# Moving the weight cast to ScalarE and the modulation product to the end of a step

## The chip, the cores and the metric

The kernel runs on one core of a Trainium2 chip. The metric is device time in microseconds, the median of several executions. The engines are TensorE (PE in the profile, with its weight loads as PEld), VectorE (DVE), ScalarE (ACT), GpSimd (POOL) and SyncE (SP). Each runs its own instruction stream in order and they meet at semaphores; ACT and SP also issue the transfers that matter here.

## What is computed

The reference is one hybrid attention layer with a product-key expert layer (PEER), followed by two conditioned transformer layers on the same 256 tokens of width 1024. Two parts of it matter here. The expert layer gives each token 8 x 16 of 16384 single-neuron experts:

```python
def peer_ffn(h, w_q, sub1, sub2, u, v):
    ...
    def step(args):
        x_c, e_c, g_c = args
        a = jnp.einsum('cd,ced->ce', x_c, u[e_c])
        w = jax.nn.gelu(a.astype(jnp.float32), approximate=False).astype(x_c.dtype) * g_c
        return jnp.einsum('ce,ced->cd', w, v[e_c])
```

and the second block's layers are modulated by a vector that depends on the condition alone, so that it can be computed at any time before:

```python
cond = jax.nn.silu(c)
for l in range(DEPTH_2):
    mod = (cond @ w_ada[l] + b_ada[l]).reshape(b, 6, d)
```

## The kernel before

The expert layer is computed densely. The 16384 experts form 128 blocks of 128; for each block the kernel multiplies all 256 tokens with the block of `u` (the act slot, into `bank[i % 2]`), applies gelu, multiplies by a dense gate `G[:, i, :]` that is zero where a token did not choose an expert, and multiplies with the block of `v` (the sum slot, accumulated in banks 4 to 7). A block is called an expert below, as in the code.

All weights come as slots of 128 x 1024 floats (512 KB) through a ring of six, loaded by SP; a slot is loaded again once PE has begun the slot behind it. Matmuls run in a rounded 32-bit format, so every operand is split in a high part, which is the operand rounded, and a low part, which is the rest, and each product takes three matmuls (`passes`, lines 745, 748 and 751). The weights are split on the chip, a half slot (128x512) at a time: ACT writes `part_hi` (`split_half`, line 1175), DVE subtracts it from the ring into `part_lo` (`rest_of_slot`, line 1748), and PE waits for `lo_ready`. Four halves of each part are kept, and ACT may write a half once PE has begun the half three ahead of it (`half_begun`).

The first 48 experts have their act slots and then their sum slots done in stages of their own. The main expert stage does the other 80, with PE going act slot, sum slot, act slot, and so on. Its steps for 78 of these are written in loops of six. In a step DVE and ACT treat one sum slot (the first slot of the step) and one act slot (the second). Their order in the first 12 turns, 72 steps, is, before the change:

- ACT: `fetch_ada` (issue the 512 KB block of the modulation weights into `roots`, line 1215, once the product before has released it through `ada_used`), two high halves of the first slot, `gelu` of the expert (line 1167), two high halves of the second slot.
- DVE: two low halves of the first slot, `modulation` (line 1775: wait for the block, multiply by the condition and add up along the row; the sum goes to a column of `ada_col`), two low halves of the second slot, `weigh` (line 1762: gelu times gate into `wgt2`; then the cast to `w_hi`, line 1755; then `w_lo`, line 1757).

There is one buffer for the modulation block. After six products the columns are copied away (line 1780). The last turn of six steps has no modulation. SP's queue issues the ring loads (line 490) and PE reads `w_hi` and `w_lo` of an expert in its sum slot, after `w_ready`.

Of the kernel before, what the change touches and what calls it, by code (L numbers as in the profile page):

```python
# [12 lines left out]
ALU = mybir.AluOpType  # L13
ACT = mybir.ActivationFunctionType
# [22 lines left out]
AHEAD = 48  # L37
# [7 lines left out]
S_PEER = S_PQ + PEER_Q  # L45
# [137 lines left out]
def build(nc, stream, consts, early, vecs, x_in, mem_in, keys_in, pos_in, cond_in, sel_in, ada_in, out):  # L183
    with ExitStack() as ctx:
        def sb(name, shape, dt=F32):
            return ctx.enter_context(nc.sbuf_tensor(name, shape, dt))

        def sem(name):
            return ctx.enter_context(nc.semaphore(name))
# [22 lines left out]
        w_hi = sb("w_hi", [P, 2, S], F32R)  # L212
        w_lo = sb("w_lo", [P, 2, S], F32R)
        roots = sb("roots", [P, 2, 512])
        root, rstd = roots[:, 0, :], roots[:, 1, :]
        act2 = sb("act2", [P, 2, S])
        wgt2 = sb("wgt2", [P, 2, S])
# [62 lines left out]
        G = arena[:, :].rearrange("p (i t) -> p i t", i=NKEY)  # L280
# [129 lines left out]
        a_full = sem("expert_act_full")  # L410
        gelu_done = sem("gelu_done")
        w_ready = sem("expert_weight_ready")
        y_step = sem("expert_sum_step")
        y_taken = sem("sums_taken")
        turn_ready = sem("angles_ready")
# [114 lines left out]
        def _(pe):  # L530
# [70 lines left out]
            def scores(a):  # L601
                qt, kt, _, full, _, h = heads1[a]
                if a >= 2:
                    pe.wait_ge(score_read, a - 1)
                b, p0 = bank[2 + a % 2], (h % 2) * HD
                for q, keys, col in (((0, S, 0), (1, S, 256)) if full else ((0, P, 0), (1, S, P))):
                    m = pe.matmul(b[:, col:col + keys], qk[p0:p0 + HD, qt, q * P:(q + 1) * P],
                                  qk[p0:p0 + HD, kt, 0:keys], start=True, stop=True)
                m.then_inc(score_full, 1)
# [438 lines left out]
        def _(act):  # L1048
# [76 lines left out]
            for a in range(16 + 2):  # L1125
                if a in (3, 7, 13):
                    t, v, width = {3: (T_V, v_dil, 384), 7: (T_MEM_V, v_mem, 256), 13: (T_VM, v_moba, 384)}[a]
# [35 lines left out]
            def gelu(i, more, dst=None):  # L1163
                act.wait_ge(a_full, more + (i + 1))
                if i >= AHEAD + 2:
                    act.wait_ge(w_ready, more + (i - 1))
                act.activation(act2[:, i % 2, :] if dst is None else dst, bank[i % 2][:, 0:S], ACT.Gelu)\
                    .then_inc(gelu_done, 1)
# [9 lines left out]
            def split_slot(n, k, uses, before):  # L1178
                for h in (2 * k, 2 * k + 1):
                    split_half(n, h, uses, before)  # L1180

            def high_parts(k, turns, slots=12):
                split_slot(S_PEER + k, k, turns * (slots // RING), turns * (2 * slots))
# [28 lines left out]
            def fetch_ada(n, more):  # L1212

                act.wait_ge(ada_used, more + (n + 1))
                act.dma_start(ada_w, ada_in[more + (ADA_EARLY + n)]).then_inc(ada_loaded, 16)
# [3 lines left out]
            with act.Fori(1, AHEAD // 12) as it:  # L1219
                for k in range(12):  # L1220
                    high_parts(AHEAD + k, it)
            k0 = 2 * AHEAD
            high_parts(k0, 0)
            high_parts(k0 + 1, 0)
            gelu(AHEAD, 0)
            high_parts(k0 + 2, 0)
            gelu(AHEAD + 1, 0)
            high_parts(k0 + 3, 0)
            turns = (NLAYER * ADA - ADA_EARLY) // 6
            with act.Fori(0, turns) as it:  # L1230
                for r in range(6):
                    fetch_ada(r, it * 6)
                    high_parts(k0 + 2 * r + 4, it)
                    gelu(AHEAD + 2 + r, it * 6)
                    high_parts(k0 + 2 * r + 5, it)
            with act.Fori(turns, (NKEY - AHEAD - 2) // 6) as it:
                for r in range(6):
                    high_parts(k0 + 2 * r + 4, it)
                    gelu(AHEAD + 2 + r, it * 6)
                    high_parts(k0 + 2 * r + 5, it)  # L1240


            def square_chunk(c, at):
# [239 lines left out]
        def _(v):  # L1483
# [132 lines left out]
            for k in range(2):  # L1616
                r = tab[:, k, :]
# [126 lines left out]
            def rest_of_slot(n, k, before):  # L1744

                for h in (2 * k, 2 * k + 1):
                    v.wait_ge(hi_ready, before + (h + 1))
                    v.tensor_tensor(part_lo[:, h % 4, :], ring[:, n % RING, (h % 2) * 512:(h % 2 + 1) * 512],  # L1748
                                    part_hi[:, h % 4, :], ALU.subtract).then_inc(lo_ready, 1)

            def low_parts(k, turns):
                rest_of_slot(S_PEER + k, k, turns * 24)

            def split_weights(src, i):
                v.tensor_copy(w_hi[:, i % 2, :], src)
                v.drain()
                v.tensor_tensor(w_lo[:, i % 2, :], src, w_hi[:, i % 2, :], ALU.subtract).then_inc(w_ready, 1)

            def weigh(i, more, gi):
                v.wait_ge(gelu_done, more + (i + 2))  # L1760
                v.wait_ge(y_step, more + (i - 1))
                v.tensor_tensor(wgt2[:, i % 2, :], act2[:, i % 2, :], gi, ALU.mult)
                v.drain()  # L1763
                split_weights(wgt2[:, i % 2, :], i)

            def weigh_ahead(i, it):

# [4 lines left out]
            def modulation(r, more):  # L1772

                v.wait_ge(ada_loaded, more * 16 + (r + 1) * 16)
                v.tensor_tensor_reduce(ada_w, ada_w, cond[:, :], 1.0, 0.0, ALU.mult, ALU.add,  # L1775
                                       ada_col[:, r % 6:r % 6 + 1]).then_inc(ada_used, 1)

            def keep_modulation(at):
                v.drain()
                v.tensor_copy(mod[:, :, :].rearrange("p a b -> p (a b)")[:, bass.ds(at, 6)], ada_col[:, :])  # L1780
                v.drain()
# [10 lines left out]
            k0 = 2 * AHEAD  # L1792
            low_parts(k0, 0)
            low_parts(k0 + 1, 0)
            weigh(AHEAD, 0, G[:, AHEAD, :])
            low_parts(k0 + 2, 0)
            low_parts(k0 + 3, 0)
            weigh(AHEAD + 1, 0, G[:, AHEAD + 1, :])
            turns = (NLAYER * ADA - ADA_EARLY) // 6
            with v.Fori(0, turns) as it:  # L1800
                for r in range(6):
                    low_parts(k0 + 2 * r + 4, it)
                    modulation(r, it * 6)
                    low_parts(k0 + 2 * r + 5, it)
                    weigh(AHEAD + r + 2, it * 6, G[:, bass.ds(it * 6 + AHEAD + r + 2, 1), :].rearrange("p a b -> p (a b)"))
                keep_modulation(it * 6 + ADA_EARLY)
            with v.Fori(turns, (NKEY - AHEAD - 2) // 6) as it:
                for r in range(6):
                    low_parts(k0 + 2 * r + 4, it)
                    low_parts(k0 + 2 * r + 5, it)  # L1810
                    weigh(AHEAD + r + 2, it * 6, G[:, bass.ds(it * 6 + AHEAD + r + 2, 1), :].rearrange("p a b -> p (a b)"))

            for l in range(NLAYER):
                vl = V_LAYER + l * VL_COLS
# [417 lines left out]
```

## Time and profile before

| | |
|---|---|
| median of 3 runs | 2209.64 us (2201.34 to 2211.24) |
| profiled execution | 2212.43 us |
| its span, first to last instruction | 2210.6 us |
| PE, weight loads | 2064.1 us (93%), 1924.6 us (87%) |
| DVE | 1504.5 us (68%) |
| ACT | 1017.4 us (46%) |
| granted TensorE clock, mean | 0.985 of full speed |
| DMA | 376 MB, mean 170 GB/s |

The profile is of one execution. Busy time counts an engine's instructions; an engine's idle time is put down to what ended it, which the profile infers from semaphores. An operation's length runs into the next one of its engine by some tenths of a microsecond, so where operations follow each other the distance of their starts is the better price. PE's matmuls overlap too, so a gap of PE is longer than its idle time shows.

### The profile page before, as it was taken

Reading aid. Unit: us, or ns where it says so; the run is one execution under the profiler, and the core shown is the slowest. Engines: PE = TensorE matmul, PEld = TensorE weight load, DVE = VectorE, ACT = ScalarE, POOL = GpSimd, SP = SyncE. Lnnn points to the kernel's source line nnn. Section 1 sums busy time; section 2 is a strip of 40 time slices with the busy share of each in tenths; the row PEclk is TensorE's granted clock in tenths of the full one; section 3 lists DMA queues with packets and bytes.
Section 4 is the critical chain, followed back from the end, with each engine's and each line's share of the span. In section 5 each row is a group of like instructions: output and inputs, shape, how many; then the busy total and the mean of one; then the engine's idle time right before and its main releaser. Section 6 shows DMA issues by size and latency. Waiting matters only on the chain.

```text
span 2210.6 us, 45642 instructions
## 1 busy us (share of the span) xinstructions
PE 2064.1 (93%) x15190; PEld 1924.6 (87%) x15190; DVE 1504.5 (68%) x3431; ACT 1017.4 (46%) x2008; POOL 256.6 (12%) x294
## 2 busy tenths in 40 slices
PE   8999999767999999999998999989998999999998
PEld 7758888756999999999998888879997889888998
DVE  5754598498777777877766467766666547776665
ACT  3331366423444444444445455544444555654444
POOL 0000299895000000000000000000000000000000
PEclk9989999999999999999999999999999999999999
DMA  7334554201557777887854543335554453344553
GB/s 298 115 115 143 219 163 162 94 0 58 182 184 241 259 260 256 271 254 256 262 178 135 173 153 113 129 120 181 187 183 134 154 181 113 100 158 138 188 181 114
DMA packets 103256, 376.06 MB, mean 170 GB/s; under 512 B 11472, under 2 KB 11744, under 8 KB 102880
## 3 DMA queue, kind: packets, MB, share of 16 engines
q1 hardware_dynamic: 88992, 323.86, 44.1%
q10 hardware_dynamic: 14144, 50.72, 6.9%
q8 instruction: 60, 0.98, 0.2%
q14 instruction: 60, 0.49, 0.1%
HBM read 373.47 MB, written 1.05 MB: 169 GB/s over the span
## 4 chain that ended last, share of the span: by engine, by line
PE 56%; issue 17%; DMA 11%; POOL 7%; DVE 4%; DVEq 3%; ACT 1%; ACTq 0%; POOLq 0%; PEldq 0%
PE bank L745 16%; PE bank L751 15%; PE bank L748 15%; DMA roots<-ada_dram 11%; POOL one_hots L1467 5%; POOL part_lo L1456 2%; DVEq L2027 1%; PE bank L927 1%; PE bank L883 1%; PE bank L965 1%; DVEq L1763 1%; PE bank L847 1%; PE bank L853 1%; PE bank L850 1%; DVE arena L2028 1%
## 5 line engine op out<-in xcount | busy, mean ns | idle before, releaser
L1175 ACT ACTIVATE part_hi<-ring 128x512 fp32r<-128x512 f32 x1080 | 663.3, 627 | 524.7 <-PE bank L748 434.3
L745 PE MATMUL bank<-u_hi,part_hi 128*128 128x256 f32 (+1 forms) x2496 | 726.4, 291 | 52.3 <-DVE u_lo L1836 18.3
L751 PE MATMUL bank<-u_hi,part_lo 128*128 128x256 f32 (+1 forms) x2496 | 706.5, 283 | 0.0
L748 PE MATMUL bank<-u_lo,part_hi 128*128 128x256 f32 (+1 forms) x2496 | 704.6, 282 | 0.0
L1748 DVE TENSOR_TENSOR part_lo<-ring,part_hi 128x512 fp32r<-128x512 f32 x672 | 450.1, 689 | 202.8 <-ACT part_hi L1175 193.5
L745 PEld LDWEIGHTS bank<-u_hi,part_hi 128*128 128x128 f32 (+1 forms) x2496 | 473.3, 190 | 69.9 <-issue 24.3
L751 PEld LDWEIGHTS bank<-u_hi,part_lo 128*128 128x128 f32 (+1 forms) x2496 | 477.5, 191 | 0.5
L748 PEld LDWEIGHTS bank<-u_lo,part_hi 128*128 128x128 f32 (+1 forms) x2496 | 475.0, 190 | 1.8 <-issue 0.5
L745 PE MATMUL bank<-w_hi,part_hi 128*128 128x256 f32 x1376 | 390.6, 284 | 2.7 <-DVE part_lo L1748 1.7
L748 PE MATMUL bank<-w_lo,part_hi 128*128 128x256 f32 x1376 | 388.9, 283 | 0.0
L751 PE MATMUL bank<-w_hi,part_lo 128*128 128x256 f32 x1376 | 388.7, 282 | 0.0
L1862 DVE TENSOR_TENSOR part_lo<-ring,part_hi 128x512 fp32r<-128x512 f32 (+1 forms) x312 | 211.7, 685 | 121.6 <-ACT part_hi L1175 111.5
L745 PEld LDWEIGHTS bank<-w_hi,part_hi 128*128 128x128 f32 x1376 | 262.8, 191 | 5.3 <-DVE part_lo L1748 3.4
L748 PEld LDWEIGHTS bank<-w_lo,part_hi 128*128 128x128 f32 x1376 | 263.2, 191 | 0.2 <-issue 0.2
L751 PEld LDWEIGHTS bank<-w_hi,part_lo 128*128 128x128 f32 x1376 | 263.1, 191 | 0.0
L1456 POOL TENSOR_TENSOR part_lo<-ring,part_hi 128x512 fp32r<-128x512 f32 x96 | 141.2, 1498 | 271.5 <-ACT part_hi L1175 268.6
L1775 DVE CUSTOM_DVE_ANT_0 roots<-roots,cond 128x1024 f32<-128x1024 f32 x72 | 88.2, 1225 | 73.9 <-DMA roots<-ada_dram 73.8
L1479 POOL MEMSET arena<- 1x2048 f32 x2 | 3.6, 1798 | 1143.8 <-DVE xT L1822 626.5
L1052 ACT ACTIVATE arena<-bank 128x256 f32<-128x256 f32 (+2 forms) x136 | 55.8, 417 | 142.7 <-PE bank L550 90.7
L550 PE MATMUL bank<-uT,ring 128*128 128x256 f32 x480 | 106.6, 383 | 6.2 <-DVE uT L1485 6.2
L1467 POOL TENSOR_SCALAR one_hots<-cst,roots 128x128 f32<-128x128 f32 x192 | 111.6, 612 | 4.7 <-PEq L791 4.2
L799 PE MATMUL bank<-one_hots 128*128 128x128 f32 x512 | 73.7, 288 | 40.4 <-POOL one_hots L1467 40.4
(266 smaller groups left out, 2500.3 us busy)
## 6 DMA issues: line engine op xcount, KB each, us to landing
ring<-stream_dram SPq DMA_DIRECT2D x606, 512.0 KB, 3.3
roots<-ada_dram ACTq DMA_DIRECT2D x72, 512.0 KB, 4.5
arena<-ada_dram ACTq DMA_DIRECT2D x24, 512.0 KB, 8.4
xT<-x_dram SPq DMA_DIRECT2D x4, 256.0 KB, 5.2
arena<-mem_dram SPq DMA_DIRECT2D x1, 1024.0 KB, 9.7
arena<-keys_dram SPq DMA_DIRECT2D x1, 1024.0 KB, 5.2
out_dram<-uT SPq DMA_DIRECT2D x2, 512.0 KB, 2.6
cst<-consts_dram SPq DMA_DIRECT2D x1, 841.0 KB, 14.4
```

The source lines that it names most:

```text
L550: m = pe.matmul(b[0:width, 0:S], w[:, c * width:(c + 1) * width], src[:, c, :], start=c == 0, stop=c == kc - 1)
L745: m = pe.matmul(o, hi, u(cc), start=first, stop=False, **flags)
L748: m = pe.matmul(o, hi, l(cc), start=False, stop=False, **flags)
L751: m = pe.matmul(o, lo, u(cc), start=False, stop=last, **flags)
L799: m = pe.matmul(bank[q][:, t * P:(t + 1) * P], hot_j[:, x, :], hot_i[:, x, :], start=True, stop=True)
L1052: return act.activation(dst, src, func, scale=scale, bias=bias).then_inc(tile_out, 1)
L1175: act.activation(part_hi[:, h % 4, 0:width], ring[:, n % RING, (h % 2) * width:(h % 2 + 1) * width], ACT.Copy).then_inc(hi_ready, 1)
L1456: pool.tensor_tensor(part_lo[:, h % 4, :], ring[:, n % RING, (h % 2) * 512:(h % 2 + 1) * 512], part_hi[:, h % 4, :], ALU.subtract).then_in ...
L1467: m = pool.tensor_scalar(hot_j[:, q * 4 + t, :], cst[:, C_IOTA:C_IOTA + P], pickT[:, 1, it * 8 + q * 4 + t:it * 8 + q * 4 + t + 1], None, ...
L1748: v.tensor_tensor(part_lo[:, h % 4, :], ring[:, n % RING, (h % 2) * 512:(h % 2 + 1) * 512], part_hi[:, h % 4, :], ALU.subtract).then_inc(l ...
L1775: v.tensor_tensor_reduce(ada_w, ada_w, cond[:, :], 1.0, 0.0, ALU.mult, ALU.add, ada_col[:, r % 6:r % 6 + 1]).then_inc(ada_used, 1)
L1862: v.tensor_tensor(part_lo[:, h % 4, 0:w], ring[:, slot_of_half(h) % RING, (h % 2) * w:(h % 2 + 1) * w], part_hi[:, h % 4, 0:w], ALU.subtra ...
```

## The change

ScalarE takes the cast to `w_hi` from VectorE. Two semaphores are added: `weighted` tells ACT that `wgt2` is there, `whi_ready` tells DVE that `w_hi` is. On ACT the cast stands between the two high halves of the second slot and takes over the wait for `y_step`. On DVE the weighting moves between the two slots' low parts, the low weight behind the second slot's, and the modulation product, which stood between the slots, comes last in the step. The two steps ahead of the loops and the last turn are changed in the same way.

```diff
@@ scalar
+            def high_weight(i, more):
+                act.wait_ge(weighted, more + (i - AHEAD + 1))
+                act.wait_ge(y_step, more + (i - 1))
+                act.activation(w_hi[:, i % 2, :], wgt2[:, i % 2, :], ACT.Copy).then_inc(whi_ready, 1)
+
+            def slot_and_weight(k, turns, i, more):
+                split_half(S_PEER + k, 2 * k, turns * 2, turns * 24)
+                high_weight(i, more)
+                split_half(S_PEER + k, 2 * k + 1, turns * 2, turns * 24)
...
             with act.Fori(0, turns) as it:
                 for r in range(6):
                     fetch_ada(r, it * 6)
                     high_parts(k0 + 2 * r + 4, it)
                     gelu(AHEAD + 2 + r, it * 6)
-                    high_parts(k0 + 2 * r + 5, it)
+                    slot_and_weight(k0 + 2 * r + 5, it, AHEAD + 2 + r, it * 6)
...
@@ vector
             def weigh(i, more, gi):
                 v.wait_ge(gelu_done, more + (i + 2))
-                v.wait_ge(y_step, more + (i - 1))
-                v.tensor_tensor(wgt2[:, i % 2, :], act2[:, i % 2, :], gi, ALU.mult)
-                v.drain()
-                split_weights(wgt2[:, i % 2, :], i)
+                v.tensor_tensor(wgt2[:, i % 2, :], act2[:, i % 2, :], gi, ALU.mult).then_inc(weighted, 1)
+
+            def low_weight(i, more):
+                v.wait_ge(whi_ready, more + (i - AHEAD + 1))
+                v.tensor_tensor(w_lo[:, i % 2, :], wgt2[:, i % 2, :], w_hi[:, i % 2, :], ALU.subtract)\
+                    .then_inc(w_ready, 1)
...
             with v.Fori(0, turns) as it:
                 for r in range(6):
                     low_parts(k0 + 2 * r + 4, it)
+                    weigh(AHEAD + r + 2, it * 6, G[:, bass.ds(it * 6 + AHEAD + r + 2, 1), :].rearrange("p a b -> p (a b)"))
+                    low_parts(k0 + 2 * r + 5, it)
+                    low_weight(AHEAD + r + 2, it * 6)
                     modulation(r, it * 6)
-                    low_parts(k0 + 2 * r + 5, it)
-                    weigh(AHEAD + r + 2, it * 6, G[:, bass.ds(it * 6 + AHEAD + r + 2, 1), :].rearrange("p a b -> p (a b)"))
                 keep_modulation(it * 6 + ADA_EARLY)
```

## Rows read from the trace of the kernel before

**Rows 1.** The page: PE's busy time and share; the chain by line.

```profile
PE 2064.1 (93%) x15190; PEld 1924.6 (87%) x15190; DVE 1504.5 (68%) x3431; ACT 1017.4 (46%) x2008; POOL 256.6 (12%) x294
...
PE bank L745 16%; PE bank L751 15%; PE bank L748 15%; DMA roots<-ada_dram 11%; POOL one_hots L1467 5%; POOL part_lo L1456 2%; DVEq L2027 1%; PE bank L927 1%; PE bank L883 1%; PE bank L965 1%; DVEq L1763 1%; PE bank L847 1%; PE bank L853 1%; PE bank L850 1%; DVE arena L2028 1%
```

**Rows 2.** View by stretches: length, busy us per engine, clock, DMA share.

```profile
690.00:1110.00 420.00, 406.04 (x3338) 399.74 (x3337) 329.08 (x637) 184.54 (x349) 0.00 (x0) 1.00 0.80 260
1120.00:1150.00 30.00, 29.99 (x252) 29.99 (x253) 18.69 (x37) 14.65 (x28) 0.00 (x0) 1.00 0.54 176
```

**Rows 3.** Timeline, ACT: first and last of five gelus without modulation; columns: start, length.

```profile
1126.02 0.38 ACT L1167 ACTIVATE act<-bank 128x256 f32<-128x256 f32 x1 [1.90 <-PE bank L751]
...
1148.79 0.38 ACT L1167 ACTIVATE act<-bank 128x256 f32<-128x256 f32 x1 [1.90 <-PE bank L751]
```

**Rows 4.** View of lines 1775 and 1215: durations (ns), first and last start; landings.

```profile
L1775 DVE CUSTOM_DVE_ANT_0 roots<-roots,cond x72: 1217/1226/1228, 683.2 to 1115.0; 128x1024 f32<-128x1024 f32 x72
...
DMA to landing us min/median/max: 3.3/4.5/6.4
```

**Rows 5.** Waits from 675 to 1115 us: total us, times, longest.

```profile
DVE roots L1775 <- DMA roots<-ada_dram: 73.8, 62, 3.0
ACT part_hi L1175 <- DVE ada_col L1775: 68.6, 44, 3.3
...
PEld bank L745 <- DVE part_lo L1748: 19.9, 30, 2.0
```

**Rows 6.** Timeline, DVE: one step from its product on.

```profile
835.53 1.23 DVE L1775 CUSTOM_DVE_ANT_0 roots<-roots,cond 128x1024 f32<-128x1024 f32 x1 [0.94 <-DMA roots<-ada_dram]
...
836.68 1.29 DVE L1748 TENSOR_TENSOR part_lo<-ring,part_hi 128x512 fp32r<-128x512 f32 x2
837.88 0.42 DVE L1762 TENSOR_TENSOR wgt<-act,arena 128x256 f32<-128x256 f32 x1
...
838.75 0.42 DVE L1757 TENSOR_TENSOR w_lo<-wgt,w_hi 128x256 fp32r<-128x256 f32 x1
839.09 1.29 DVE L1748 TENSOR_TENSOR part_lo<-ring,part_hi 128x512 fp32r<-128x512 f32 x2
```

**Rows 7.** Timeline, ACT: the fetch behind that product, and the high parts behind the fetch.

```profile
836.93 0.34 ACTq L1215 DMA_DIRECT2D roots<-ada_dram  x1
837.40 1.25 ACT L1175 ACTIVATE part_hi<-ring 128x512 fp32r<-128x512 f32 x2 [0.98 <-DVE ada_col L1775]
```

**Rows 8.** The cast (grouped by line, 680 to 1115 us); ACT's squares of one size (timeline).

```profile
L1755 DVE CAST w_hi<-wgt 128x256 fp32r<-128x256 f32 x72 | 21.2, 295 | 5.3
...
1155.91 2.74 ACT L1245 ACTIVATE sq<-xT 128x256 f32<-128x256 f32 x8 [1.02 <-DVE xT L1822]
```

**Rows 9.** Timeline, ACT and DVE: a high half, and the low half that waited for it.

```profile
684.39 0.62 ACT L1175 ACTIVATE part_hi<-ring 128x512 fp32r<-128x512 f32 x1
...
685.05 1.29 DVE L1748 TENSOR_TENSOR part_lo<-ring,part_hi 128x512 fp32r<-128x512 f32 x2 [0.62 <-ACT part_hi L1175]
```

**Rows 10.** Timeline: ring load, fetch, product; first and last of 16 such triples.

```profile
695.68 0.33 SPq L490 DMA_DIRECT2D ring<-stream_dram  x1
...
696.86 0.34 ACTq L1215 DMA_DIRECT2D roots<-ada_dram  x1
...
702.82 1.23 DVE L1775 CUSTOM_DVE_ANT_0 roots<-roots,cond 128x1024 f32<-128x1024 f32 x1 [2.52 <-DMA roots<-ada_dram]
...
1089.73 0.33 SPq L490 DMA_DIRECT2D ring<-stream_dram  x1
...
1091.02 0.34 ACTq L1215 DMA_DIRECT2D roots<-ada_dram  x1
...
1095.91 1.23 DVE L1775 CUSTOM_DVE_ANT_0 roots<-roots,cond 128x1024 f32<-128x1024 f32 x1 [1.44 <-DMA roots<-ada_dram]
```

**Rows 11.** Timeline: PE begins the last act slot with modulation; the ring load behind it.

```profile
1116.85 0.39 PE L745 MATMUL bank<-u_hi,part_hi 128*128 128x256 f32 x1 [1.38 <-DVE part_lo L1748]
...
1117.41 0.33 SPq L490 DMA_DIRECT2D ring<-stream_dram  x1
```

More of the change, by code:

```diff
@@ L412, in build @@
         w_ready = sem("expert_weight_ready")
+        weighted = sem("expert_weighted")
+        whi_ready = sem("expert_weight_high_ready")
         y_step = sem("expert_sum_step")
@@ L1225, in _ @@
             gelu(AHEAD, 0)
-            high_parts(k0 + 2, 0)
+            slot_and_weight(k0 + 2, 0, AHEAD, 0)
             gelu(AHEAD + 1, 0)
-            high_parts(k0 + 3, 0)
+            slot_and_weight(k0 + 3, 0, AHEAD + 1, 0)
             turns = (NLAYER * ADA - ADA_EARLY) // 6
@@ L1239, in _ @@
                     gelu(AHEAD + 2 + r, it * 6)
-                    high_parts(k0 + 2 * r + 5, it)
+                    slot_and_weight(k0 + 2 * r + 5, it, AHEAD + 2 + r, it * 6)
             def square_chunk(c, at):
@@ L1796, in _ @@
             low_parts(k0 + 2, 0)
+            low_weight(AHEAD, 0)
+            weigh(AHEAD + 1, 0, G[:, AHEAD + 1, :])
             low_parts(k0 + 3, 0)
-            weigh(AHEAD + 1, 0, G[:, AHEAD + 1, :])
+            low_weight(AHEAD + 1, 0)
             turns = (NLAYER * ADA - ADA_EARLY) // 6
@@ L1809, in _ @@
                     low_parts(k0 + 2 * r + 4, it)
+                    weigh(AHEAD + r + 2, it * 6, G[:, bass.ds(it * 6 + AHEAD + r + 2, 1), :].rearrange("p a b -> p (a b)"))
                     low_parts(k0 + 2 * r + 5, it)
-                    weigh(AHEAD + r + 2, it * 6, G[:, bass.ds(it * 6 + AHEAD + r + 2, 1), :].rearrange("p a b -> p (a b)"))
+                    low_weight(AHEAD + r + 2, it * 6)
             for l in range(NLAYER):
```

## The prediction

> **What bounds the kernel now.** I read the page's busy shares and its chain first, then the stage the change touches. PE is busy for 93% of the span, so most of the kernel is matrix work; but the chain names a transfer, `roots<-ada_dram`, for 11% of it [rows 1], some 240 us, and that transfer belongs to the edited stage. The view by stretches shows the stage from both sides: from 690 to 1110 us PE has 406 us of work in 420 and DMA is 80% busy; from 1120 to 1150 us the same expert code without the modulation keeps PE full and DMA at 54% [rows 2]. There an expert takes (1148.79 - 1126.02)/4 = 5.69 us between activations [rows 3]. With modulation, 72 products start from 683.2 to 1115.0 us, one per 431.8/71 = 6.08 us [rows 4]. The edited stage thus loses 0.39 us per expert, 28 us in all; no edit there can win more.
>
> The waits say what holds it: DVE waits 73.8 us for the ada block (62 times), ACT's high parts 68.6 us behind the product's end, and PE's weight loads 19.9 us for low parts [rows 5]. It is a loop. The product starts at 835.53, the next fetch is issued at 836.93: 1.40 us [rows 6, 7]. I went through all 71 steps, and every one shows 1.40 (+/-0.01): the fetch always waits for the product. So the period is 1.40 us plus the time from fetch to next product, 4.68 us on average, which is about the landing time (3.3 to 6.4 us, median 4.5 [rows 4]).
>
> **The change part by part.** *Cast.* 80 casts of 128x256 leave DVE, 295 ns each [rows 8], with a drain. DVE is busy 329 of 420 us [rows 2], so it gains idle time only, unless it stands on a loop. ACT gets 80 copies of that size. None is in the trace; the nearest is line 1245, same size, SBUF to SBUF: eight in 2.74 us, 0.34 us each [rows 8]. Bounds: 0.30 us (DVE's cast) and 0.42 us (the weighting product's length [rows 6]); I take 0.34. ACT has room (185 of 420 us [rows 2]); what matters is where the copy stands. No edit touches POOL. SP's ring loads are issued by PE's progress, so they move with it.
>
> *The new waits.* The copy waits for the weighting product on DVE; behind it in ACT's queue stand the second slot's second high half and the next fetch. The wait for `y_step` moves along; the sum it asks for ended a slot earlier, nothing. The low weight on DVE waits for the copy, which is over before the low half ahead of it: nothing.
>
> *The product moved last.* The transfer loop stays: `fetch_ada` is still first in ACT's step and still waits for the product before it. But that product now stands at the end of DVE's step, and ACT issues the next step's high parts only behind the fetch. Before, a whole slot of low parts followed the product, already cast, and kept PE fed. Now DVE can do nothing until ACT has passed the fetch and cast a half. That closes a second loop, through all of DVE's step. From the start of one product:
>
> - to the fetch, 1.40 us; fetch to the first high half, 837.40 - 836.93 = 0.47 [rows 6, 7]: 1.87
> - that half, 0.62, and hand-over to DVE, 685.05 - 684.39 - 0.62 = 0.04 [rows 9]: 2.53
> - two low halves to the weighting, 837.88 - 836.68 = 1.20, and the weighting, 0.42 [rows 6]: 4.15
> - hand-over to ACT. Not shown by itself; between 0.04 (the other direction [rows 9]) and 0.17 (the 1.40 less the product's 1.23 [rows 6, 7], register work included). I take 0.04: 4.19
> - the copy, 0.34: 4.53; the second slot's second high half, 0.62, and hand-over 0.04: 5.19
> - its low half, half of 1.20, to the low weight: 5.79; low weight to the next operation, 839.09 - 838.75 = 0.34 [rows 6]: **6.13**.
>
> The first low half of the second slot fits beside the copy, the activation beside the first low parts. With the two bounds the loop is 6.09 to 6.34 us. It is as long as the whole period now, and the landing does not go away: each step takes the longer of 6.13 and 1.40 + landing. So early landings no longer make up for late ones.
>
> *How long the landings will be.* PE starts the first slot's matmuls when its low half is done, near 2.53 + 0.69 + 0.1 = 3.3 us into the loop, and the second slot 2.85 us on. Ring loads follow 0.56 us behind (a slot begun at 1116.85, its load issued at 1117.41 [rows 11]), so one is issued about 1 us ahead of each fetch and the next about 2.4 behind. In the trace 16 of the 72 fetches have a ring load 0.7 to 1.35 us ahead; the first runs from 696.86 to 702.82, the last from 1091.02 to 1095.91 [rows 10]. Their mean is 4.79 us. With each sum 1.40 + gap below 6.13 lifted to it, the mean period is 6.31 us; with all 72 it is 6.34.
>
> *Edges.* The first product comes later: the second slot's first half starts at 684.39 [rows 9], then copy and second half, low half and low weight put it near 686.9, against 683.2 [rows 4]: +3.7. At the other end PE began the last second slot at 1116.85 [rows 11], 1.9 us behind the last product, so the next slot could begin 2.85 later, 4.75 behind it; afterwards it begins 2.9 behind it, as nothing but the last product and the copy of the six columns stands ahead. Sum 3.7 - 1.85 = +1.8 us.
>
> **Sum.** 71 x (6.31 - 6.08) + 1.8 = 16.3 + 1.8 = +18 us. Against the profiled execution's 2212.4 us (span 2210.6 and 1.8 around it): 2230. That execution lies 2.8 us above the median of the runs shown, so the forecast for the median is **2228 us**, +0.8%.
>
> **The rivals.** *A, the loop alone (no change).* The landings shorten until the new loop covers them: a period of 6.13, 71 x 0.05 + 1.8 = +5 us: 2215. For it: the ring loads will be better spaced, and the six fetches with more than 2.5 us of quiet behind them average 4.45 us. Against: 28 of 72 landings are too late for it. The Trainium skill (DMA: Bandwidth & Descriptors, Anatomy of one DMA) fits 2.0 us plus bytes over 436 GB/s for one transfer on the gpsimd path; for 512 KB that is an estimate of 3.2 us, by which this rival would be the forecast. The trace does not agree in this stage: median 4.5 us [rows 4], with DMA 80% busy.
>
> *B, PE becomes the bound (faster).* Both slots' low parts now stand ahead of the landing wait, so PE's 19.9 us behind low parts could vanish, and the period would be 5.69: 71 x -0.39 + 1.8 = -26 us: 2184. It decides if the new loop comes below 5.7 us and landings below 4.3. The loop would have to be 0.43 shorter than summed, more than the copy and its hand-over together; and ACT would have to pass a fetch it now waits for 44 times [rows 5].
>
> *C, much slower.* Late landings and the loop add up instead of overlapping: a late product delays ACT's high parts, PE starves, ring loads bunch up and delay the next landing. The seven fetches with a load 0.7 to 1.2 us ahead average 5.0 us; with the loop at 6.34 each step would be near 6.6: 71 x 0.52 + 1.8 = +39 us: 2249, and beyond if it builds up.
>
> *That it does nothing:* the code path is the only one in the stage; the likeliest way to see no change is A.
>
> **How the numbers follow.** Within 0.5% is about what a measurement of this kernel can tell from no change: 2199 to 2221. Chances: forecast 0.60 (2221 to 2245), A 0.28, B 0.06, C 0.06. Faster 0.06, same 0.28, slower 0.66. The range leaves out B and the far end of C: from 2206, a little under A with the loop at its lower bound (6.09, +2 us, 2212), to 2250.
>
> **What would show it.** Right: the products still 1.40 us ahead of every fetch; ACT's wait for the product's end grown from 68.6 us to well over 150, in nearly every step; DVE idle ahead of the first low half of each step, about 1.3 us, released by ACT's high part; DVE's wait for the ada block down from 73.8 to some 15 us; products 6.2 to 6.5 us apart, hardly any under 6.1; PE waiting at the first matmul of the summing slot (`w_hi`) where now it is that of the other slot. Wrong: products 5.7 apart and PE without gaps (B); spacing even at 6.1 with no wait for the block (A). The step I trust least is the landing time, then the copy with its hand-overs.

## The result and the profile after

| | before | after |
|---|---|---|
| median | 2209.74 us of 4 runs (2201.34 to 2211.24) | 2225.40 us of 4 runs (2223.75 to 2226.42) |
| profiled execution, its span | 2212.43 us, 2210.6 us | 2226.42 us, 2224.6 us |
| period of the products, (last start - first start)/71 | 6.08 us | 6.23 us |
| one block, issue to landing (min, median, max) | 3.3, 4.5, 6.4 us | 4.0, 4.7, 5.4 us |

The ratio is 1.0078 [1.0052, 1.0104]: slower by 15.7 us, where +18 us was forecast.

First the page of the kernel after: busy times, the chain by line and PE's group of first matmuls in the summing slot (busy, mean ns, idle time before them and what ended it).

```profile
PE 2078.7 (93%) x15190; PEld 1930.7 (87%) x15190; DVE 1484.3 (67%) x3351; ACT 1043.3 (47%) x2088; POOL 256.6 (12%) x294
...
PE bank L747 15%; PE bank L753 15%; PE bank L750 15%; POOL one_hots L1480 5%; DMA roots<-ada_dram 4%; ACT part_hi L1177 3%; POOL part_lo L1469 2%; DVE roots L1790 2%; DVE part_lo L1761 1%; DVEq L2046 1%; PE bank L929 1%; PE bank L885 1%; PE bank L967 1%; ACTq L1217 1%; DVE wgt L1774 1%
...
L747 PE MATMUL bank<-w_hi,part_hi 128*128 128x256 f32 x1376 | 397.1, 289 | 19.8 <-DVE part_lo L1761 16.9
```

Against [rows 1] the transfer's share of the chain has fallen from 11% to 4%, and links of DVE and ACT (the product, the low half, the high half, the fetch, the weighting) have come in. PE's wait now stands at the first matmuls of the summing slot. In the kernel before (675 to 1115 us) these waited for 1.7 us in total, and the first matmuls of the act slot for 12.2.

The view of the product's and the fetch's lines and the view by stretches:

```profile
L1790 DVE CUSTOM_DVE_ANT_0 roots<-roots,cond x72: 1215/1224/1227, 690.0 to 1132.3; 128x1024 f32<-128x1024 f32 x72
...
DMA to landing us min/median/max: 4.0/4.7/5.4
```

```profile
700.00:1120.00 420.00, 402.00 (x3238) 388.34 (x3238) 303.04 (x552) 200.70 (x405) 0.00 (x0) 1.00 0.77 253
```

72 products start in 442.3 us instead of 431.8 [rows 4]. PE does less in the same time (402 of 420 us, where [rows 2] has 406) at the same granted clock, 1.00: the stage lost time to waits, not to slower matmuls.

The waits from 675 to 1130 us (us in total, times, longest):

```profile
DVE part_lo L1761 <- ACT part_hi L1177: 120.4, 147, 1.4
ACT part_hi L1177 <- DVE ada_col L1790: 115.6, 40, 3.6
ACT part_hi L1177 <- PE bank L750: 96.4, 34, 3.5
PEld bank L747 <- DVE part_lo L1761: 34.2, 72, 1.1
...
DVE roots L1790 <- DMA roots<-ada_dram: 2.4, 7, 0.7
```

Against [rows 5]: DVE's wait for the block has gone from 73.8 to 2.4 us, and ACT's wait ahead of the first high half from 68.6 to 115.6 + 96.4 = 212 us. The second of these two lines names PE, but it is the same wait: the timelines show one such gap of about 3 us per step, each with a fetch in it, nearly always 0.47 or 0.54 us before the high half. A wait for several semaphores is put down to the one that the profile saw last. Some such waits were there before too: counted alike in both kernels, as the idle time of ACT's first operation behind each fetch, it is 82 us in 66 of the 72 steps before and 210 us in all 72 after.

One step on the timelines of DVE, ACT, SP and PE (start, length, operation, idle before):

```profile
844.81 1.22 DVE L1790 CUSTOM_DVE_ANT_0 roots<-roots,cond 128x1024 f32<-128x1024 f32 x1
...
847.34 1.30 DVE L1761 TENSOR_TENSOR part_lo<-ring,part_hi 128x512 fp32r<-128x512 f32 x2 [1.30 <-ACT part_hi L1177]
848.56 0.42 DVE L1774 TENSOR_TENSOR wgt<-act,arena 128x256 f32<-128x256 f32 x1
...
849.98 0.69 DVE L1761 TENSOR_TENSOR part_lo<-ring,part_hi 128x512 fp32r<-128x512 f32 x1 [0.40 <-ACT part_hi L1177]
850.59 0.42 DVE L1778 TENSOR_TENSOR w_lo<-wgt,w_hi 128x256 fp32r<-128x256 f32 x1
851.03 1.23 DVE L1790 CUSTOM_DVE_ANT_0 roots<-roots,cond 128x1024 f32<-128x1024 f32 x1
...
846.21 0.34 ACTq L1217 DMA_DIRECT2D roots<-ada_dram  x1
846.68 1.15 ACT L1177 ACTIVATE part_hi<-ring 128x512 fp32r<-128x512 f32 x2 [2.84 <-DVE ada_col L1790]
...
849.01 0.42 ACT L1229 ACTIVATE w_hi<-wgt 128x256 fp32r<-128x256 f32 x1 [0.19 <-DVE wgt L1774]
849.33 0.61 ACT L1177 ACTIVATE part_hi<-ring 128x512 fp32r<-128x512 f32 x1
...
845.35 0.33 SPq L492 DMA_DIRECT2D ring<-stream_dram  x1
...
848.65 0.33 SPq L492 DMA_DIRECT2D ring<-stream_dram  x1
...
848.09 0.39 PE L747 MATMUL bank<-w_hi,part_hi 128*128 128x256 f32 x1 [0.21 <-DVE part_lo L1761]
```

This is the second loop, row by row. Product 844.81, fetch 846.21 (1.40, as in all 71 steps), high half 846.68 (0.47), low half 847.34 (0.66), weighting 848.56 (1.22), copy 849.01 (0.45), second high half 849.33 (0.32), low half 849.98 (0.65), low weight 850.59 (0.61). From there to the next product it is 0.33 where the block has landed, 6.11 us in all; here it is 0.44, as the block was a little late. The shortest steps of the trace are 6.10 us.

**Where the 14.0 us between the profiled executions lie.** The first and the last activation of the stage bound it, in the timelines of ACT, before and then after:

```profile
675.51 0.39 ACT L1167 ACTIVATE act<-bank 128x256 f32<-128x256 f32 x1 [1.90 <-PE bank L751]
```

```profile
677.98 0.39 ACT L1169 ACTIVATE act<-bank 128x256 f32<-128x256 f32 x1 [1.90 <-PE bank L753]
...
1163.83 0.38 ACT L1169 ACTIVATE act<-bank 128x256 f32<-128x256 f32 x1 [1.90 <-PE bank L753]
```

With 1148.79 of [rows 3], the stage has grown from 473.28 to 485.85 us, by 12.6: 442.3 - 431.8 = 10.5 in the steps and 2.1 at the edges. 2.5 us lie ahead of the stage, in a part that the change does not touch, and -1.0 behind it.

### The profile page after: what moved, and what is told of

The parts are those of the page before. It is cut to its first block, busy times and chain, and to the rows that moved or that the text cites. A ratio compares the mean times of both kernels' runs of the same rounds, so it can differ in the third digit from the quotient of the medians.

```text
span 2224.6 us, 45578 instructions
## 1 busy us (share of the span) xinstructions
PE 2078.7 (93%) x15190; PEld 1930.7 (87%) x15190; DVE 1484.3 (67%) x3351; ACT 1043.3 (47%) x2088; POOL 256.6 (12%) x294
## 4 chain that ended last, share of the span: by engine, by line
PE 54%; issue 20%; DVE 7%; POOL 7%; DMA 4%; ACT 4%; DVEq 2%; ACTq 1%; POOLq 0%; PEldq 0%
PE bank L747 15%; PE bank L753 15%; PE bank L750 15%; POOL one_hots L1480 5%; DMA roots<-ada_dram 4%; ACT part_hi L1177 3%; POOL part_lo L1469 2%; DVE roots L1790 2%; DVE part_lo L1761 1%; DVEq L2046 1%; PE bank L929 1%; PE bank L885 1%; PE bank L967 1%; ACTq L1217 1%; DVE wgt L1774 1%
## 5 line engine op out<-in xcount | busy, mean ns | idle before, releaser
L1761 DVE TENSOR_TENSOR part_lo<-ring,part_hi 128x512 fp32r<-128x512 f32 x672 | 458.0, 691 | 305.8 <-ACT part_hi L1177 297.1
L747 PE MATMUL bank<-w_hi,part_hi 128*128 128x256 f32 x1376 | 397.1, 289 | 19.8 <-DVE part_lo L1761 16.9
L1054 ACT ACTIVATE arena<-bank 128x256 f32<-128x256 f32 (+2 forms) x136 | 55.8, 417 | 143.7 <-PE bank L552 96.4
L552 PEld LDWEIGHTS bank<-uT,ring 128*128 128x128 f32 x480 | 93.1, 194 | 22.3 <-issue 9.3
```

Source lines behind the costliest of these rows:

```text
L552: m = pe.matmul(b[0:width, 0:S], w[:, c * width:(c + 1) * width], src[:, c, :], start=c == 0, stop=c == kc - 1)
L747: m = pe.matmul(o, hi, u(cc), start=first, stop=False, **flags)
L1054: return act.activation(dst, src, func, scale=scale, bias=bias).then_inc(tile_out, 1)
```

## The experiments

Every kernel was compared with the kernel before on the same chip; "period" is (last product start - first)/71 of its profile.

### The changed kernel once more

> The changed kernel as it is, to stand beside the other runs of this call and beside the half-block run: ratio to before 1.005 to 1.010, products 6.2 to 6.25 us apart.

Measured: 2225.40 against 2211.13 us, 1.0070 [1.0057, 1.0084]. The product's line and its wait for the block in this second profile:

```profile
L1790 DVE CUSTOM_DVE_ANT_0 roots<-roots,cond x72: 1218/1225/1229, 684.3 to 1130.0; 128x1024 f32<-128x1024 f32 x72
```

```profile
DVE roots L1790 <- DMA roots<-ada_dram: 5.9, 16, 0.9
```

The period is 445.7/71 = 6.277 us, so what the trace tells of a period here is good to some 0.05 us. The stage is 489.3 us long in this profile (first activation at 672.32, last at 1161.66), 16.1 more than before, where the first profile has 12.6.

### The product last, and nothing else

```diff
                     low_parts(k0 + 2 * r + 4, it)
-                    modulation(r, it * 6)
                     low_parts(k0 + 2 * r + 5, it)
                     weigh(AHEAD + r + 2, it * 6, ...)
+                    modulation(r, it * 6)
```

> The kernel before with one edit: the modulation product moved to the end of DVE's step; the cast stays on DVE. Loop theory (the product at the end makes ACT's fetch, and with it the next high parts, wait for DVE's whole step): from product to product 2.53 us to the first low half, then two low pairs of 1.20, weighting 0.50, cast 0.37, low weight 0.34, together 6.14 us, as long as the loop of the changed kernel; so some 12 to 16 us over before, ratio 1.005 to 1.008, products 6.1 to 6.3 us apart. Copy theory (the cast on ACT and its hand-overs are the cost): ratio 1.000.

Measured: 2235.82 against 2213.11 us, 1.0101 [1.0081, 1.0121]. The product's line, its wait for the block and DVE's timeline of this kernel:

```profile
L1775 DVE CUSTOM_DVE_ANT_0 roots<-roots,cond x72: 1216/1219/1227, 687.2 to 1139.1; 128x1024 f32<-128x1024 f32 x72
```

```profile
DVE roots L1775 <- DMA roots<-ada_dram: 0.5, 2, 0.2
```

```profile
846.32 1.22 DVE L1775 CUSTOM_DVE_ANT_0 roots<-roots,cond 128x1024 f32<-128x1024 f32 x1
...
848.85 2.65 DVE L1748 TENSOR_TENSOR part_lo<-ring,part_hi 128x512 fp32r<-128x512 f32 x4 [1.30 <-ACT part_hi L1175]
851.41 0.42 DVE L1762 TENSOR_TENSOR wgt<-act,arena 128x256 f32<-128x256 f32 x1
...
852.62 1.22 DVE L1775 CUSTOM_DVE_ANT_0 roots<-roots,cond 128x1024 f32<-128x1024 f32 x1
```

The move alone does the damage, and more than expected (1.005 to 1.008): the period is 6.365 us. The loop is the same up to the first low half (2.53 us); then come four low halves (2.56), the weighting, the cast and the low weight (1.21), 6.30 in this step. DVE hardly waits for a block any more (0.5 us), so this is the loop without landings. The cast on ACT shortens that loop: 6.365 against 6.23 and 6.28 in the two profiles of the changed kernel, 6 to 10 us over 71 steps. In the medians this does not stand out, since the intervals of the two ratios overlap.

### The cast on ScalarE with the product between the slots, twice

Both forms start from the kernel after and put the product back between the slots' low parts, the first behind the weighting, the second ahead of it.

```diff
                     weigh(AHEAD + r + 2, it * 6, ...)
+                    modulation(r, it * 6)
                     low_parts(k0 + 2 * r + 5, it)
                     low_weight(AHEAD + r + 2, it * 6)
-                    modulation(r, it * 6)
```

> The changed kernel with one edit: the modulation product back between the slots, behind the weighting; the cast stays on ACT. Loop theory: the second loop is gone, the fetch loop of before decides again, 1.40 us plus a landing of 4.6 to 4.7: products 6.0 to 6.1 us apart, ratio to before 0.997 to 1.001. Copy theory: the cast on ACT costs as in the changed kernel, ratio near 1.006 to 1.008.

Measured for the first form: 2241.15 against 2213.11 us, 1.0122 [1.0099, 1.0145], a period of 6.52 us: missed. The waits from 675 to 1130 us, a weighting with the product behind it on DVE, and the fetch of that product's block:

```profile
DVE wgt L1774 <- ACT act L1169: 105.3, 71, 3.1
```

```profile
832.82 0.42 DVE L1774 TENSOR_TENSOR wgt<-act,arena 128x256 f32<-128x256 f32 x1 [1.58 <-ACT act L1169]
833.16 1.22 DVE L1790 CUSTOM_DVE_ANT_0 roots<-roots,cond 128x1024 f32<-128x1024 f32 x1
...
828.66 0.34 ACTq L1217 DMA_DIRECT2D roots<-ada_dram  x1
```

The weighting waits for its activation in nearly every step, and the product queues behind it. Here the block had landed at 832.08, 3.4 us behind its fetch, and the product starts 1.08 us later. It is so in 30 of the 71 steps, by 1.0 us on average; in the other 41 the product still starts as its block lands. Over all steps the product starts 0.45 us behind the landing, where it was 0.07 in the kernel before: 0.38 of the 0.44 us by which the period has grown. So PE's act slot and the activation came to stand in the transfer's loop. The second form takes them out again:

```diff
                     low_parts(k0 + 2 * r + 4, it)
+                    modulation(r, it * 6)
                     weigh(AHEAD + r + 2, it * 6, ...)
                     low_parts(k0 + 2 * r + 5, it)
                     low_weight(AHEAD + r + 2, it * 6)
-                    modulation(r, it * 6)
```

> The changed kernel with the product back between the slots, this time ahead of the weighting (first slot's low parts, product, weighting, second slot's low parts, low weight); the cast stays on ACT. In the run that had the weighting ahead of the product, DVE waited 105 us for gelu ahead of the weighting, so that gelu, and with it PE's act slot, stood in the fetch loop. If that was the cause of its 1.2%, this order takes gelu out of the fetch loop: products 6.0 to 6.15 us apart, ratio 0.996 to 1.002. If the cast on ACT costs by itself, it stays slower: ratio 1.006 to 1.012.

Measured: 2230.23 against 2209.67 us, 1.0091 [1.0065, 1.0116], a period of 6.31 us: better than the first form, but not the time of before that was expected. ACT's timeline and the product ahead of it on DVE:

```profile
844.26 1.22 DVE L1790 CUSTOM_DVE_ANT_0 roots<-roots,cond 128x1024 f32<-128x1024 f32 x1 [1.34 <-DMA roots<-ada_dram]
...
845.86 0.42 ACT L1229 ACTIVATE w_hi<-wgt 128x256 fp32r<-128x256 f32 x1 [1.49 <-DVE wgt L1774]
846.11 0.34 ACTq L1217 DMA_DIRECT2D roots<-ada_dram  x1
```

Now the weighting stands behind the product, the copy waits for the weighting, and the next fetch stands behind the copy in ACT's queue: product to fetch takes 1.85 us here and 2.00 on average, instead of 1.40. That 0.60 is more than the 0.22 by which the period exceeds before's; the rest of the period, 4.31 us, was shorter than before's 4.68. A part of the 0.22 goes with PE's clock: in the stage four stretches of 3.4 us, each right behind a PE gap of 1.9 to 3.0 us, ran at the lower of its two levels (granted clock 0.50, 1.2 GHz), where the kernel before has one. At half speed the three more are worth at most an estimated 5 us of the 16. The measured ratio also lies where the expectation put a cast that costs by itself; against that speaks the next experiment, which has the same cast and no loss. In both places tried, the early weighting gets in the way of the fetch or of the product. A cast on ACT with everything else left as before, weighting behind the second slot included, was not tried.

### The fetch behind the first slot's high parts

```diff
-                    fetch_ada(r, it * 6)
                     high_parts(k0 + 2 * r + 4, it)
+                    fetch_ada(r, it * 6)
                     gelu(AHEAD + 2 + r, it * 6)
```

> The changed kernel with one edit: ACT issues the fetch behind the two high halves of the first slot instead of ahead of them. Loop theory: DVE finds the next high halves ready when the product ends; DVE's own work needs some 4.8 us per step, so the step falls back to the fetch loop, 1.40 + landing, 5.9 to 6.1 us: ratio to before 0.993 to 1.001, ACT's wait for the product's end no longer followed by a DVE wait for high parts. If the end of the product were not what holds ACT's high parts, nothing would change: ratio 1.006 to 1.008.

Measured: 2211.37 against 2213.11 us, 0.9993 [0.9975, 1.0010], a period of 6.065 us. The waits:

```profile
DVE roots L1790 <- DMA roots<-ada_dram: 40.6, 52, 2.5
```

This is the changed kernel with two lines exchanged, the cast still on ACT, and its loss is gone. The high parts no longer queue behind the fetch, DVE waits for the block again, and the period is before's (6.08): 1.40 plus the landing. It is the place of the fetch in ACT's queue that closes the second loop, as the prediction had it.

### Half of the block, in both kernels

```diff
-                act.dma_start(ada_w, ada_in[more + (ADA_EARLY + n)]).then_inc(ada_loaded, 16)
+                act.dma_start(ada_w[:, 0:512], ada_in[more + (ADA_EARLY + n)][:, 0:512]).then_inc(ada_loaded, 16)
...
-                v.tensor_tensor_reduce(ada_w, ada_w, cond[:, :], 1.0, 0.0, ALU.mult, ALU.add,
+                v.tensor_tensor_reduce(ada_w, ada_w, cond[:, :], 0.25, 0.0, ALU.mult, ALU.add,
```

These two kernels leave out half of the modulation weights and scale the product by 0.25, so their output is another one; the product's length stays (1219 ns).

In the kernel after:

> The changed kernel fetching only the first half of each modulation block (128x512 instead of 128x1024; the product still runs over the whole width, so half of the modulation weights are left out of the result). Loop theory: the landing was hidden by the second loop but for 2.4 us, so the time falls by no more than some 2 to 5 us: ratio to before 1.004 to 1.007. Landing theory (the prediction's share of late landings, 0.18 us per step, and transfers as the bound): the step falls towards 5.7 us, ratio 0.988 to 0.995.

In the kernel before:

> The kernel before fetching only the first half of each modulation block (the product still runs over the whole width; half of the modulation weights are left out of the result). Loop theory: before is held by 1.40 us plus a landing and by nothing else, so with a landing of 3.3 to 3.7 us PE decides: products 5.7 to 5.8 us apart, ratio 0.987 to 0.991. In the changed kernel the same edit brought the step only to 6.14. If before were held by DVE's own work or the number of transfers, ratio 0.996 to 1.000.

Measured: after with half a block 2217.71 against 2213.11 us, 1.0024 [1.0012, 1.0036]; before with half a block 2187.94 against 2209.67 us, 0.9903 [0.9887, 0.9920]. The product's lines and landings, first of the kernel after so changed, then of the kernel before:

```profile
L1790 DVE CUSTOM_DVE_ANT_0 roots<-roots,cond x72: 1216/1219/1220, 684.5 to 1120.7; 128x1024 f32<-128x1024 f32 x72
...
DMA to landing us min/median/max: 3.1/3.3/3.7
```

```profile
L1775 DVE CUSTOM_DVE_ANT_0 roots<-roots,cond x72: 1217/1219/1228, 684.4 to 1088.7; 128x1024 f32<-128x1024 f32 x72
...
DMA to landing us min/median/max: 3.1/3.8/5.3
```

Half a transfer takes the kernel before all the way to 404.3/71 = 5.69 us, PE's own pace [rows 3]; what held it was the landing. The kernel after stops at 436.2/71 = 6.144 us with no wait for a block at all. That is its second loop, alone. What its landings add is then 6.23 - 6.144 = 0.09 us per step in the first profile and 6.277 - 6.144 = 0.13 in the second, 6 to 9 us over 71 steps. That is more than the 2 to 5 us expected, and the ratio of the kernel after so changed, 1.0024, is below the 1.004 to 1.007.

### A second copy in the loop

```diff
                 act.wait_ge(y_step, more + (i - 1))
+                act.activation(act2[:, i % 2, :], wgt2[:, i % 2, :], ACT.Copy)
                 act.activation(w_hi[:, i % 2, :], wgt2[:, i % 2, :], ACT.Copy).then_inc(whi_ready, 1)
```

> The changed kernel with a second copy of the same size ahead of the weight copy on ACT (into the activation buffer that is no longer needed). Loop theory: the copy stands on the second loop between the weighting and the second slot's second high half, so each step grows by one copy distance, 0.32 us: products near 6.5 us apart, 72 x 0.32 = 23 us over the changed kernel, ratio to before 1.016 to 1.020. If the copy lies in ACT's idle time (ACT is busy 47%), nothing: the ratio of the changed kernel.

Measured: 2239.27 against 2211.13 us, 1.0127 [1.0109, 1.0144]. ACT's timeline, and the product's line:

```profile
849.19 0.42 ACT L1229 ACTIVATE act<-wgt 128x256 f32<-128x256 f32 x1 [0.36 <-DVE wgt L1775]
849.51 0.40 ACT L1230 ACTIVATE w_hi<-wgt 128x256 fp32r<-128x256 f32 x1
```

```profile
L1791 DVE CUSTOM_DVE_ANT_0 roots<-roots,cond x72: 1216/1219/1220, 690.4 to 1147.7; 128x1024 f32<-128x1024 f32 x72
```

The ratio is below the 1.016 to 1.020 expected. The copies start 0.32 us apart, and the period is 457.3/71 = 6.441: 0.30 above the bare loop. So the copy stands on the loop in full. Against the changed kernel's 6.23 it is only 0.21, less than expected: in the longer loop no block is late any more (no wait for one is listed), so the copy takes over the landings' share.

### Smaller transfers in two halves, on either order

Each block is fetched as two halves, each half of the buffer with its own semaphores; half 0 is fetched at the start of ACT's step and half 1 behind the activation; half 0's product stands between the slots and half 1's last. The second kernel does the same in the order of after, with the cast on ACT.

```diff
-                    fetch_ada(r, it * 6)
+                    fetch_ada(0, r, it * 6)
                     high_parts(k0 + 2 * r + 4, it)
                     gelu(AHEAD + 2 + r, it * 6)
+                    fetch_ada(1, r, it * 6)
                     high_parts(k0 + 2 * r + 5, it)
```

> The kernel before with each modulation block fetched and multiplied as two halves of 512 columns, each with its own semaphores and sum column, so that a half is fetched while the other is still to be used: fetch of half 0 ahead of the first slot's high parts, of half 1 behind gelu; product of half 0 between the slots, of half 1 last in DVE's step. Loop theory: each half's loop is some 0.8 us plus a landing of 3 to 3.7 us, under the 5.69 us of PE: step 5.7 to 5.8 us, ratio 0.987 to 0.992. If a product at the end of the step always blocks ACT, whatever is fetched where: ratio 1.000 or above.

> The changed kernel with the same two half blocks: first slot's low parts, weighting, product of half 0, second slot's low parts, low weight, product of half 1; the cast on ACT. Loop theory: with the fetch loops short the weighting's wait for gelu falls in DVE's slack and PE decides: step 5.7 to 5.8 us, ratio 0.987 to 0.992, as the same edit without the cast on ACT. Copy theory: the cast on ACT costs 0.2 us and more per step, ratio 0.994 or above.

Measured: 2242.16 and 2245.25 against 2209.67 us, 1.0157 [1.0134, 1.0180] and 1.0155 [1.0132, 1.0178]: both missed, on the other side. ACT's and DVE's timeline of the first:

```profile
850.67 0.69 DVE L1778 CUSTOM_DVE_ANT_0 roots<-roots,cond 128x512 f32<-128x512 f32 x1
...
858.61 0.69 DVE L1778 CUSTOM_DVE_ANT_0 roots<-roots,cond 128x512 f32<-128x512 f32 x1 [1.62 <-DMA roots<-ada_dram]
...
853.19 0.38 ACT L1167 ACTIVATE act<-bank 128x256 f32<-128x256 f32 x1 [1.96 <-PE bank L751]
853.32 0.38 ACTq L1215 DMA_DIRECT2D roots<-ada_dram  x1
```

PE's first matmul behind a gap in the same kernel, and the stretch that follows (length, busy us per engine, clock, DMA share):

```profile
731.99 0.39 PE L745 MATMUL bank<-w_hi,part_hi 128*128 128x256 f32 x1 [2.01 <-DVE part_lo L1751]
```

```profile
732.50:735.90 3.40, 3.40 (x18) 3.40 (x18) 3.25 (x9) 1.29 (x3) 0.00 (x0) 0.50 0.82 277
```

Half 1 is multiplied at 850.67, but its next fetch stands behind an activation and goes out at 853.32, 2.65 us later (2.06 on average), where the shortest steps show 0.86; its product waits at 858.61. Each half still has one buffer, so each has the old loop, now with a later issue. That is read from rows and not shown by an experiment: another place for that fetch was not tried with two buffers. It is not all of the loss either. PE's clock fell more often here: in seven stretches of 3.4 us in the stage the granted clock is 0.50 (1.2 GHz), each right behind a PE gap of 2.0 to 3.2 us. At half speed that is an estimated 12 us, against 1.7 for the one such stretch in the kernel before, in a stage that has grown by 30 us: up to a third of the loss.

### Three half buffers in turn

The kernel before, with blocks fetched as halves into three half buffers in turn (the third takes over SBUF that is no longer in use then). Both half products stand between the slots; a fetch waits for the product three halves earlier, so one and a half steps lie between the release of a buffer and its next use, instead of one.

```diff
+        ada_buf = (roots[:, 0, :], roots[:, 1, :], ada_third[:, :])
...
+                act.dma_start(ada_buf[q % 3], ada_in[it * 6 + (ADA_EARLY + q // 2)][:, (q % 2) * 512:(q % 2 + 1) * 512])\
+                    .then_inc(ada_loaded[q % 3], 16)
...
-                    fetch_ada(r, it * 6)
+                    fetch_ada(2 * r + 1, it)
                     high_parts(k0 + 2 * r + 4, it)
+                    fetch_ada(2 * r + 2, it)
...
-                    modulation(r, it * 6)
+                    modulation(2 * r, it)
+                    modulation(2 * r + 1, it)
```

> The kernel before with modulation blocks fetched as halves of 512 columns into three half buffers in turn (the third stands where the positions stood, which are no longer needed), both products between the two slots as before. A half's fetch waits for the product three halves earlier, so each half has a step and a half from release to use instead of one whole. Loop theory: no transfer stands on the path, PE decides: products of a step 5.7 to 5.8 us apart, ratio to before 0.987 to 0.992. If twice the number of transfers and fetches is itself what made the two-half kernels slow, ratio above 1.005.

Measured: 2183.95 against 2211.13 us, 0.9887 [0.9871, 0.9904], faster than both kernels. The view by stretches, and the product's line with the landings:

```profile
690.00:1090.00 400.00, 400.00 (x3374) 400.00 (x3374) 338.04 (x786) 189.44 (x353) 0.00 (x0) 1.00 0.80 275
```

```profile
L1787 DVE CUSTOM_DVE_ANT_0 roots<-roots,cond x96: 683/686/693, 682.5 to 1086.6; 128x512 f32<-128x512 f32 x96
...
DMA to landing us min/median/max: 3.4/3.7/5.8
```

PE has no gap in 400 us, DVE waits for a block once (1.0 us), and the period is (1086.6 - 682.5)/71 = 5.69 us (both rows are first halves). The bytes are those of before and DMA is as busy, 0.80. From a fetch to its product there are now 4.4 to 7.9 us (median 5.8), and the product starts 1.9 us behind the landing in the median, where before it was mostly 0.02; only among the first five fetches do landings take longer than 4.4 us. As there are 144 transfers here too, their number was not what made the two-halves kernels slow.

## Why the prediction came out as it did

- **What bounds the kernel before: right.** 1.40 us from product to fetch plus a landing. Half a block frees it to 5.69 us, and so do three buffers.
- **The second loop: right, in its path and its size.** 6.13 us were summed; the kernel after without late landings takes 6.144. The terms: the copy's distance to the next operation 0.32 (taken 0.34), low halves to the weighting 1.22 (1.20), low weight to product 0.33 (0.34). Product last alone slows the kernel, and the fetch behind the high parts heals it, so the path through ACT's queue is shown.
- **The hand-over to ACT, taken at 0.04: right within 0.01.** 848.56 + 0.42 = 848.98, the copy at 849.01.
- **The landings' share: mis-sized.** The step that failed is "How long the landings will be". It put 0.18 us per step on top of the loop, 71 x 0.18 = 12.8 us; measured were 0.09 to 0.13, 6 to 9 us. Not the mean was off but the spread: the 16 landings average 4.75 us, those of the kernel after 4.71 and 4.76 in its two profiles, yet only the late ones lengthen a step. The place of the ring loads was right: one goes out 846.21 - 845.35 = 0.86 us ahead of the fetch and the next 2.44 behind it (about 1 and 2.4 were worked out). But the 16 fetches of [rows 10] come from a trace in which the distances change from step to step, and gaps as long as 5.96 us are among them (696.86 to 702.82, shown there as the first of the 16; the first is the fetch at 690.91, with 4.54). In the kernel after the distances hardly vary (in most steps 0.8 to 1.1 us ahead and 2.44 to 2.52 behind), and the landings draw together, to 4.0 to 5.4 us (5.7 in the second profile) from 3.3 to 6.4. 41 of 72 still exceed 6.13 - 1.40 = 4.73, by 0.7 at most (40 and 1.0 in the second profile). That the even distances are the reason is not shown.
- **The edges: 2.1 us for 1.8, in part by luck.** From the stage's first activation to the first product 12.0 us instead of 7.7, +4.3 (3.7 were worked out); from the last product to the last activation 31.5 instead of 33.8, -2.3 (-1.85). Each end was off by about half a microsecond, and the two misses cancel.
- **The sum.** In the stage +12.6 us for +18 (+16.1 in the second profile): 71 x (6.31 - 6.23) = 5.7 us of the first profile's miss lie in the steps, namely 6.7 of the landings' share less 1.0 for a loop 0.014 longer. The medians differ by 15.7 us. The profiled execution has 2.5 us ahead of the stage that belong to no step of the prediction, so part of the nearness of 2225.4 to 2228 is luck.
- **The rivals.** *A* (2215) is how the kernel after behaves with half a block, 2217.7; with whole blocks the landings still reach beyond the loop, though less than forecast. The Trainium skill (DMA: Bandwidth & Descriptors, Anatomy of one DMA), whose fit is for one transfer on the gpsimd path and gives an estimate of 3.2 us for 512 KB, does not match these blocks after the change either: issued by ACT, with DMA 77% busy, their median is 4.7 us. *B* (2184) fell, as ACT did have to pass the fetch in every step; the three half buffers reach its time, 2184, without the change. *C* fell: late landings and loop did not add up (the longest step, 6.86 us, is 1.40 plus its landing of 5.44 and 0.02), and the ring loads keep an even distance instead of bunching up.
- **What would show it.** As written came: products 1.40 us ahead of every fetch, 212 us of ACT waiting, DVE idle 1.30 us ahead of the first low half, no step under 6.1, PE waiting at the `w_hi` matmuls. Not so the wait for the block, 2.4 and 5.9 us for 15, nor the spacing: half of the steps are shorter than 6.19 us, under the 6.2 to 6.5 given, though the mean is 6.23.

Left open: why a half block's median landing is 3.3 us in the kernel after and 3.8 in the kernel before, where it went along with a shorter period; whether the even distance from the ring loads is what draws the landings together; how the times in the two-halves kernels divide between the later issue, three transfers in flight and the clock.

## What to carry to other kernels

Where a transfer has one buffer, write its loop down from the rows: release, issue, landing, use; the period cannot be shorter, however the compute around it is arranged. An issue that waits in a compute engine's queue holds back everything behind it, so ask, before moving the operation that releases it, what stands behind the wait and who feeds on that. What pays is a longer lead for the transfer, and buffers in smaller pieces can give it: one and a half buffers in three halves took 1.1% off the kernel before, where the new order around one buffer had added 0.8%.

## What the runs showed that was not expected

- The same 512 KB transfer at nearly the same DMA load (0.80 and 0.77 busy) landed within 3.3 to 6.4 us when the period followed the landings, and within 4.0 to 5.4 (5.7 in the second profile) when another loop set the period. It went together in the other kernels too: 4.2 to 5.2 with the product last and 4.0 to 5.0 with the second copy, where a compute loop sets the period, and 3.3 to 6.0 with the fetch moved behind the high parts, where the landing does. Landings picked from a kernel of the one kind overstate the late ones of the other.
- ACT's copy of 128x256 is recorded with 418 ns, but the next operation starts 0.32 us after it; the distance, not the length, is what the loop paid (0.30 us for a second one).
- Two kernels with smaller transfers (256 KB, median 3.9 to 4.0 us) were slower than the one with whole blocks by 1.6%, and a third with the same 144 transfers was faster by 1.1%. The rows point to when each could be issued, not to how long it took.
- PE's waits cost twice in some kernels: right behind a PE gap of 2.0 to 3.2 us the granted clock fell to 0.50 for 3.4 us, seven times in the first two-halves kernel's stage; before has one such stretch, behind a gap of 1.85 us. The seven steps took 9.4 to 10.6 us from activation to activation, where the median is 5.8. The kernel after has none in either profile; its longest PE gap in the stage, the first 5 us aside, is 1.1 us.
